# A decoder layer on 8 cores: projection in one pass, then search and attention, becomes one program with a projection in two passes

## The edit

The projection goes over the tokens twice: the first pass makes the index columns and the A columns, and stores the transposed normalised tokens in DRAM (`XT`); the second reads them back and makes the B columns, with weights that were converted in the first pass, stored (`WB`) and loaded into the same four weight tiles. The two blocks become one, and one planner orders all of it. The scores of the first `XP` = 3 search groups use the PSUM pair of the projection's transposes, so search may begin once the index keys of sequence 0 are stored; attention waits for the end of the projection. SBUF areas of the projection are used again later, so each mask is stored in DRAM (`Mask`) and comes back with the keys and values. The key buffers go from 3 to 5, the feature banks in PSUM from 3 to 2, those of the normalisation sums from 2 to 1; planner biases change.

```diff
@@ -41,10 +41,10 @@
     ([(18, 17), (9, 8)], [16]),
     ([(14, 13), (7, 6), (5, 4)], [12, 10]),
 ]
-NKV = 3
-MR = 140
-PACE = 1.052
-LATE = {"ci": -0.24, "be": -0.8, "ss": 0.36, "cd": -0.11, "aq": 0.03, "up": 0.27, "fc": 0.45, "cm": -0.81, "ca": 0.48, "sk": -0.19, "f1": 0.2, "ft": 0.02, "a1": -0.05, "fp": -0.03, "kl": -0.5}
+NKV = 5
+XP = 3
+PACE = 0.809
+LATE = {"ci": 0.22, "be": -0.38, "ss": 0.43, "cd": -0.11, "aq": 0.03, "up": 0.14, "fc": 0.45, "cm": -0.81, "ca": 0.48, "sk": -0.19, "f1": 0.35, "ft": 0.02, "fp": -0.03, "kl": 0.5, "tr": 0.24, "rt": -0.68, "bl": -0.38, "sq": 1.25, "fa": -0.28, "to": -1.13, "gd": -0.31, "vl": 0.25, "ql": -0.14, "fl": -0.77, "jq": 0.04}
 SLOW = 1.08
...
+FMA = [(4, 128 * j, 128, "qi", 128 * j, None) for j in range(2)] + [(4, 256, 64, "ki", 0, None)]
+FMA += [(0, 128 * j, 128, "Qa", 128 * j, 0) for j in range(4)] + [(1, 128 * j, 128, "Ka", 128 * j, 1) for j in range(4)]
+FMB = [(0, 128 * j, 128, "Qb", 128 * j, 2) for j in range(4)] + [(1, 128 * j, 128, "Kb", 128 * j, 3) for j in range(4)]
+TMA = [(2, "v", "Va"), (3, "g", "Ga")]
+TMB = [(2, "v", "Vb"), (3, "g", "Gb")]
...
+def project_items(NB, NG):
     NQ = NB * NG
-    fm = [(q, f) for q in range(NQ) for f in range(NF)]
-    tm = [(0, tt, j) for j in range(4) for tt in range(4)]
-    tm += [(q, tt, j) for q in range(1, NQ) for tt in range(4) for j in range(4)]
+    jm = [(s, s % NQ, f) for s in range(2 * NQ) for f in (FMA if s < NQ else FMB)]
+    tm = [(s, s % NQ, tt, f) for s in range(2 * NQ) for tt in range(4) for f in (TMA if s < NQ else TMB)]
...
+            s = k // 4
+            yield it("sp", 0.45, ("xl", k), [("xn", k - 2)] if k > 1 else [], lat=4.5)
+            yield it("act", 1.05, ("sq", k), [("xl", k), ("k1",)] + ([("tr", k - 2)] if k > 1 else []))
+            yield it("act", 0.2, ("lx", k), [("sq", k)])
+            yield it("act", 0.12, ("ex", k), [("lx", k)])
+            yield it("dve", 0.68, ("xn", k), [("ex", k)])
+            yield it("pe", SLOW * 0.47, ("tr", k), [("xn", k), ("cl0",)] + (tokens_done(s - 2) + [("xt", s - 2)] if s > 1 else []), "lA")
+            yield it("act", 0.905, ("cx", k), [("tr", k)] + (tokens_done(s - 2) + [("xt", s - 2)] if s > 1 else []), None, ("lA", ("tr", k)))
+            if k % 4 == 3:
+                yield it("sp", 0.45, ("xt", s), [("cx", k - 1), ("cx", k)], lat=5.0)
+    def reload():
+        for s in range(NQ, 2 * NQ):
+            yield it("sp", 0.45, ("xr", s), [("xt", s - NQ)] + tokens_done(s - 2) + ([("xt", s - 2)] if s - 2 < NQ else []), lat=6.5)
+    def ready(s, tt=3):
+        return [("cx", 4 * s + t) for t in range(tt + 1)] if s < NQ else [("xr", s)]
+    def weight_in(s, k):
+        return [("gd", cast_of[k]), ("gp", cast_of[k])] if s < NQ else [("w2", k)]
...
-    P = Plan({"lg": 2, "fb": 1, "pv": 1, "db": 1})
+    P = Plan({"lg": 2, "fb": 1, "pv": 1, "db": 1, "lA": 1, "pf": 2, "pt": 2, "pS": 1})
+    NG = S // 512
+    first, pj = project_streams(NB, NG)
+    jm, tm = pj["jm"], pj["tm"]
...
+    early = [m for m, (n, _, _) in enumerate(steps) if blocks[n][0] < XP]
+    gains = [n for n in range(len(jm)) if jm[n][2][5] is not None]
+    over_banks = [("jo", len(jm) - 1), ("jo", len(jm) - 2), ("to", len(tm) - 1), ("to", len(tm) - 2), ("wo", pj["tend"][NQ1 - 1]),
+                  ("jl", gains[-1]), ("jl", gains[-2]), ("rt", 31), ("cx", 4 * NQ1 - 1), ("sr", early[-1])]
+    over_all = over_banks + [("js", len(jm) - 1), ("js", len(jm) - 2), ("ts", len(tm) - 1), ("ts", len(tm) - 2)]
+    over_prep = [("tr", 4 * NQ1 - 1), ("tr", 4 * NQ1 - 2), ("wm", pj["tend"][NQ1 - 1])] + [("jm", n) for n in range(len(jm)) if jm[n][0] == NQ1 - 1 and jm[n][2][0] == 4]
+    over_tables = [("nb", 31)] + [("es", k) for k in range(28, 32)] + [("gd", len(pj["halves"]) - 1), ("gp", len(pj["halves"]) - 1)]
+    over_casts = [("gs", 9), ("gs", 10)]
...
     def score_pe():
         for m, (n, k0, h) in enumerate(steps):
             wid = min(1024, 128 * (blocks[n][2] + 1) - k0)
-            yield it("pe", SLOW * (0.1 + 0.00022 * wid), ("sk", m), [("ql", n), ("ci", n), ("kil", blocks[n][1])] + ([("ss", m - 2)] if m > 1 else []), "lg")
+            yield it("pe", SLOW * (0.1 + 0.00022 * wid), ("sk", m), [("ql", n), ("ci", n), ("kil", blocks[n][1])] + ([("ss", m - 2)] if m > 1 else []) + (over_banks if blocks[n][0] >= XP else []), "lA" if blocks[n][0] < XP else "lg")
...
-                o = mask_gone[first_of[x] + k]
-                yield it("dve", 0.13 + 0.000522 * 128 * (i + 1), ("fm", x, k), [("fx", x)] + ([att_end[o]] if o is not None else []))
+                n = first_of[x] + k
+                yield it("dve", 0.13 + 0.000522 * 128 * (i + 1), ("fm", x, k), [("fx", x)] + ([("mo", n - 2)] if n > 1 else over_prep))
+                yield it("pool", 1.05, ("mo", n), [("fm", x, k)], lat=3.5)
...
     def kv_sp():
         for v in range(len(kv)):
             old = [("aq", kv_end[v - NKV]), ("ap", kv_end[v - NKV])] if v >= NKV else []
-            yield it("sp", 0.86, ("kl", v), old + ([("al", kv[v][0])] if kv[v][1] == 0 else []), lat=4.5)
+            x, b, i = att[kv[v][0]]
+            yield it("sp", 1.3, ("kl", v), old + ([("mo", first_of[x] + mask_of[b, i][1])] if x is not None else []) + (over_all if v < NKV else []) + ([("al", kv[v][0])] if kv[v][1] == 0 else []), lat=4.5)
...
-            after = [("al", j), ("kl", kv_of[j, c])] + ([("fm",) + mask_of[b, i]] if x is not None else [("nc",)])
+            after = over_banks + [("nb", 7), ("al", j), ("kl", kv_of[j, c])] + ([("nc",)] if x is None else [])
...
-            at = (n - b * 4 * NU) * PACE
+            at = min((n - b * 4 * NU) * PACE + XP * ROUNDS, NGR * ROUNDS - 1)
...
-    P.run([consts(), out_w(), out_work(0), out_work(1),
+    P.run([consts(), att_sp(), kv_sp(), att_pv(), att_ex(), att_qk(),
+           out_w(), out_work(0), out_work(1),
+           score_sp(), score_pe(), score_act(), score_dve(),
+           *first,
            sel_dve(0), sel_dve(1), sel_act(0), sel_act(1), sel_pe(0), sel_pe(1),
-           score_sp(), score_pe(), score_act(), score_dve(),
-           att_sp(), kv_sp(), att_pv(), att_ex(), att_qk(),
            dil_sp(), dil_v(), dil_pv(), dil_ex(), dil_qk()])
-    return P, dict(groups=groups, blocks=blocks, att=att, steps=steps, chunks=chunks, chunk0=chunk0, kv=kv, kv_of=kv_of, kv_end=kv_end,
-                   att_end=att_end, mask_at=mask_at, mask_gone=mask_gone, mask_end=mask_end, mask_of=mask_of, units=units, NU=NU, tiles=tiles, step_end=step_end, end_of=end_of, first_of=first_of)
...
+    XT_d = dscr("XT", [NB * NG, 128, 8, 512], BF16).ap()
+    WB_d = dscr("WB", [4, 128, 8, 512], BF16).ap()
+    M_d = dscr("Mask", [NB, NT, 128, S], FP8).ap()
...
+        xs = [laid(areaM, 4096 * j, 4096, F32) for j in range(2)]
+        xn = [laid(areaM, 8192 + 2048 * j, 2048, BF16) for j in range(2)]
+        Wix = laid(areaM, 12288, 5184, BF16).rearrange("p (c n) -> p c n", c=8)
+        bones = laid(areaM, 17472, 256, BF16)
+        Wt = [laid(areaR, 8192 * j, 8192, BF16).rearrange("p (c n) -> p c n", c=8) for j in range(4)]
+        xnT = [laid(areaR, 32768 + 8192 * j, 8192, BF16).rearrange("p (c t) -> p c t", c=8) for j in range(2)]
...
+        mst = [laid(areaM, 4096 * j, 4096, FP8) for j in range(2)]
+        Kr = [laid(areaM, 8192 + 2048 * j, 2048, BF16) for j in range(2)] + [laid(areaR, 2048 * j, 2048, BF16) for j in range(NKV - 2)]
+        Kr = [k.rearrange("p (c k) -> p c k", c=4) for k in Kr]
+        Vr = [laid(areaM, 12288 + 2080 * j, 2080, BF16) for j in range(2)] + [laid(areaR, 2048 * (NKV - 2) + 2080 * j, 2080, BF16) for j in range(NKV - 2)]
+        Vr = [v.rearrange("p (t f) -> p t f", t=2) for v in Vr]
+        Mr = [laid(areaM, 16448 + 256 * j, 256, FP8) for j in range(NKV)]
+        at = 4128 * (NKV - 2)
...
+        pf = [pair[2][:, 0:512], pair[2][:, 512:1024]]
+        pt = [pair[1][:, 0:512], pair[1][:, 512:1024]]
+        pS = dbk
+        pTr = pair[0][:, 0:512].bitcast(BF16)
...
+                    if x is None:
+                        nm = nmc[:, 128 * (1 - i + c):128 * (2 - i + c)]
+                    else:
+                        nm = Mr[kv_of[j, c] % NKV][:, kk]
...
+                elif kind == "mo":
+                    x, b, i = blocks[n]
+                    for s, v in need(("fm", x, n - first_of[x])):
+                        e.wait_ge(s, v)
+                    e.dma_start(out=M_d[b, i, :, 0:128 * (i + 1)], in_=mst[n % 2][:, 0:128 * (i + 1)]).then_inc(sem[f"mo{n % 2}"], 16)
...
+                elif kind == "kl":
+                    j, c = kv[n]
+                    x, b, i = att[j]
+                    for s, v in need(*over_all, *([("mo", first_of[x] + mask_of[b, i][1])] if x is not None else []), *([("aq", kv_end[n - NKV]), ("ap", kv_end[n - NKV])] if n >= NKV else [])):
+                        e.wait_ge(s, v)
+                    w = min(2, i + 1 - c)
```

(157 more changed lines are left out.)

1486 lines of the change are left out of this document (654 added, 832 removed).

## The computation

```python
D_MODEL, BATCH, SEQ, HEAD_DIM, N_HEADS_A, N_HEADS_B = 1024, 16, 4096, 64, 8, 8
xn = rms_norm(x, norm_gain)
proj = einsum('bsd,de->bse', xn, w_in)
qa, ka, va, za, qi, ki, wi, qb, kb, vb, zb = split(proj, split_points)
qa, ka, qb, kb = (rms_norm per head of each)
# A, for each block of 128 queries
rel = einsum('bqhd,bsd->bqhs', qi, ki)                       # 4 index heads of 64
score = where(causal, einsum('bqhs,bqh->bqs', relu(rel), wi) * idx_scale, -inf)
top_val, top_idx = top_k(score, 256)
a_out = softmax(qa . ka[top_idx] * scale + bias_table[bucket]) @ va[top_idx]
# B: keys t - j*dilation for (window, dilation) in (128,1), (512,4), (2048,16), merged by denominators
b_out = dilated_attention(qb, kb, vb, bias_b)
x = x + concat(a_out * silu(za), b_out * silu(zb)) @ w_out
```

## Where the time went without the edit

| what | value |
| --- | --- |
| time, median of 3 runs | 5849.88 us (5812.72 to 5861.46) |
| profiled execution: own time, span | 5858.42 us, 5855.3 us |
| PE busy | 4756.1 us (81%) |
| ScalarE busy | 3931.7 us (67%) |
| VectorE busy | 3805.0 us (65%) |
| DMA, over the span | 772.92 MB, 753586 packets, of which 235168 under 512 B |
| span and mean granted TensorE clock, cores 0 to 3 (median) | 5850.5 us, 0.861 |
| span and mean granted TensorE clock, cores 4 to 7 (median) | 5710.4 us, 0.917 |

### One profiled run, no edit

How to read it: one execution, slowest core, us unless ns; L and a number is a source line. 1 busy time by engine, 2 the same in 40 slices (tenths; PEclk the granted TensorE clock), 3 DMA queues, 4 the chain that set the end, 5 groups by cost and what they waited for, 6 DMA issues and landing times.

```text
span 5855.3 us, 155403 instructions; the slowest of 8 cores (5701.9 to 5855.3 us)
## 1 busy us (share of the span) xinstructions
PE 4756.1 (81%) x59804; PEld 2641.6 (45%) x59804; DVE 3805.0 (65%) x5018; ACT 3931.7 (67%) x4786; POOL 1205.6 (21%) x1562
## 2 busy tenths in 40 slices
PE   5998888888556788878888888887888798788876
PEld 2333333333224544545555554554455454455543
DVE  3332233332278877877889887988788766688752
ACT  3455556655354588988888775657788887677753
POOL 3321222221100110121111123351222222211111
PEclk8777889988756798989888988889888889899988
DMA  7332122221220244344454566666444355765656
GB/s 226 117 99 76 65 80 80 69 79 62 88 85 22 63 140 128 104 133 127 132 144 124 153 197 218 187 190 197 117 130 126 103 138 154 236 195 155 188 161 194
DMA packets 753586, 772.92 MB, mean 132 GB/s; under 512 B 235168, under 2 KB 657216, under 8 KB 746208
## 3 DMA queue, kind: packets, MB, share of 16 engines
q1 hardware_dynamic: 661440, 485.81, 29.7%
q0 software_dynamic: 91424, 277.17, 14.0%
HBM read 587.13 MB, written 175.62 MB: 130 GB/s over the span
## 4 chain that ended last, share of the span: by engine, by line
PE 26%; DVE 17%; issue 12%; ACT 11%; DMA 5%; SPq 1%; DVEq 0%; POOL 0%; ACTq 0%; POOLq 0%
PE pair L953 7%; DVE s_lane L1120 6%; DVE s_lane L1118 4%; PE pair L969 4%; ACT s_pbuf L1061 4%; PE pair L1032 3%; DMA s_Vr<-Va 3%; ACT s_rbuf L1047 3%; ACT s_lane L1056 3%; PE pair L974 3%; PE pair L1002 2%; PE pair L985 2%; PE pair L994 2%; DVE s_score L1096 2%; ACT s_turns L1065 2%
## 5 line engine op out<-in xcount | busy, mean ns | idle before, releaser
L1061 ACT ACTIVATE s_pbuf<-pair 128x1024 bf16<-128x1024 f32 x1056 | 1062.1, 1023 | 462.5 <-PE pair L974 421.0
L1056 ACT ACTIVATE s_lane<-s_score,s_cand 128x1664 fp8e5<-128x1664 f32 (+7 forms) x496 | 1031.4, 2080 | 105.4 <-DVE s_cand L1152 86.6
L1118 DVE TENSOR_SCALAR s_lane<-s_score,s_cand 128x3328 uint8<-128x3328 f32 (+10 forms) x682 | 981.5, 1439 | 47.9 <-DVE s_cand L1152 2.1
L1120 DVE TENSOR_SCALAR s_lane<-s_score,s_cand 128x3200 uint8<-128x3200 f32 (+10 forms) x682 | 933.8, 1369 | 0.0
L953 PE MATMUL pair<-s_lane,s_ident 128*128 128x64 f16 x24924 | 928.2, 202 | 5.6 <-DVE s_lane L1120 3.2
L953 PEld LDWEIGHTS pair<-s_lane,s_ident 128*128 128x128 bf16 x24924 | 879.8, 104 | 23.3 <-issue 16.3
L1233 POOL DMA_DIRECT2D Bres<-s_turns x384 | 418.9, 1091 | 2076.6 <-ACT s_turns L1069 1023.3
L969 PE MATMUL pair<-s_ident,s_masks 128*128 128x512 bf16 x2100 | 711.5, 414 | 146.8 <-DMA s_Vr<-Va 58.3
L1096 DVE SCALAR_TENSOR_TENSOR s_score<-s_rbuf,s_wi_all,s_score 128x1024 f32<-128x1024 f32 (+7 forms) x624 | 688.6, 1112 | 149.8 <-ACT s_rbuf L1047 119.1
L1047 ACT ACTIVATE s_rbuf<-pair 128x1024 f32<-128x1024 f32 (+7 forms) x624 | 534.7, 887 | 287.3 <-PE pair L941 259.8
L612 PE MATMUL pair<-s_xnT,s_W 128*128 128x512 bf16 (+1 forms) x2432 | 653.8, 425 | 10.7 <-DVE s_fst L740 9.2
(11 more groups left out here) (110 smaller groups left out, 5449.7 us busy)
## 6 DMA issues: line engine op xcount, KB each, us to landing
s_Vr<-Va SPq DMA_DIRECT2D x512, 260.0 KB, 4.2
s_Kr<-KaT SPq DMA_DIRECT2D x512, 256.0 KB, 3.3
Bres<-s_turns POOLq DMA_DIRECT2D x384, 130.0 KB, 3.8
s_turns<-Bres POOLq DMA_DIRECT2D x192, 260.0 KB, 4.7
s_xs<-x SPq DMA_DIRECT2D x64, 512.0 KB, 4.4
s_xf<-x POOLq DMA_DIRECT2D x64, 512.0 KB, 6.2
out<-s_xf POOLq DMA_DIRECT2D x64, 512.0 KB, 4.5
s_turns<-Vb SPq DMA_DIRECT2D x384, 65.0 KB, 3.0
```

Source lines behind the costliest of these rows:

```text
L1056: e.activation(out=lane[x % 2][:, at:at + w].bitcast(FP8), in_=score[x % 2][:, c0:c0 + w], func=ACTF.Sign, bias=cand[x % 2][:, k:k + 1].bi ...
L1061: e.activation(out=pbuf[n % 2][:], in_=lg[aplan.slot("lg", ("aq", n))][:], func=ACTF.Exp, scale=0.125).then_inc(sem2["ae"], 1)
L1118: i = e.tensor_scalar(out=o, in0=score[x % 2][:, c0:c0 + w], scalar1=T, scalar2=None, op0=ALU.is_ge)
L1120: i = e.tensor_scalar(out=o, in0=score[x % 2][:, c0:c0 + w], scalar1=T, scalar2=60.0, op0=ALU.is_ge, op1=ALU.add)
```

## Measured

The kernel now needs 7.1% less time.

The changed kernel took 5422.83 us (median of 4 runs, 5405.1 to 5508.39) where the kernel before took 5855.67 us (median of 4): ratio 0.929, interval 0.9205 to 0.9374. By this measure the kernel before took 5711 us (21 dies over all comparisons, 5698 to 5738) and the changed one 5379 us (8 dies, 5345 to 5410): 332 us less, a ratio of 0.942. The rest of the 0.929 is not the change.

The account below looks back on a forecast made before the run. TensorE was taken as nearest to a bound, sharing the limit with VectorE in search and attention. 1,591 us at 88% is 1,810; 3,165 at 87% is 3,640; together 5,450, with better clock 5,430 us, range 5,250 to 5,660.

Parts of the forecast that it names:

- the sign: Whole kernel: faster with chance 0.88, within 1% 0.05, slower 0.07.
- the sum: Whole kernel: TensorE's projection part, 1,810 us, and the remainder, 3,640 us, together 5,450 us; with better clock 5,430 us.
- The handover: Between projection and search: the stretch with TensorE busy 72 of 120 us at a clock of 0.68 goes.
- The moved work: Three search groups of sequence 0 go under the projection: 600 us of VectorE and 285 us of TensorE.
- TensorE's share afterwards: After the projection: with VectorE relieved, TensorE busy 87% instead of 83%, so 3,165 us of work take 3,640 us.
- TensorE's time itself: Whole kernel: TensorE's work before the change is 4756 us in all, 1,306 us of it before 1,580 us.
- Masks and tokens through DRAM: DMA: some 66 MB more at a share of 0.44 to 0.58, behind five key buffers, off the path.
- The rival: Projection: with two feature banks, chains queue behind compares and counts, 2,050 us; whole kernel 5,950 us; slower 0.07.

## Afterwards

### Why the prediction was right: the sign and the size held, by terms that were off both ways

The forecast was 5,430 us; measured were 5422.83 us. That the change gains, and that it does so by closing idle time, is borne out. The steps of the sum hold less well than the total. It had TensorE busy 4,756 us at 87 to 88%; measured at full clock were some 4,440 us at 82 to 83%. Too much work and too little idle time cancelled, so that the total came within 10 us is luck.

**What gained.** No single part did. Counted by the mean span of a die at full clock, the 332 us (5711 to 5379) are 122 us for the search under the projection, 95 us for the new biases of the planner, and 115 us for the rest, the projection in two passes, five key buffers and masks in DRAM. They were taken back one after another: without search ahead of the projection's end the kernel took 5501 us; with the old biases too, 5596. Taken back alone in the changed kernel, five buffers instead of three are worth 119 us (5498 against 5379), about as much as the whole rest, and loading the masks costs 46 us (5333 without). The changed kernel itself took 5350 us in one comparison and 5389 in another, so each part may be off by some 30 us, and the cost of the mask loads most of all; the parts need not add up in another order.

**Where the overlap gained.** Not under the projection, where TensorE's idle time rose from 185 to 245 us, but behind it. Without the search ahead TensorE is busy 254 of the 440 us behind the projection (before: 239), at a clock of 0.72, because attention has no masks to work with yet (16 matmuls add one in that stretch); with it 340, at 0.94, with 308 such matmuls. That is 86 of the 92 us of idle time that the overlap saves in all; the rest of the program gives as much as the projection loses. A further 33 us are TensorE's busy time, with the higher clock. The handover that the forecast gave to the new structure is closed by the search, not by joining the two blocks.

**The moved work.** "The change moves the first three search groups under the projection", 600 us of VectorE and 285 us of TensorE. The trace has 42 of their 93 rounds there, 363 us more of VectorE and about 120 us more of TensorE (1317.6 on core 5 against 1198.5 on core 4 before). The step overlooked that the second pass leaves TensorE hardly a gap: it was busy 396.8 of its last 400 us, at a clock of 1.00 (2.4 GHz), and the planner gives a tie to the projection, which stands earlier in its list. Putting the search first there gave nearly the split that was forecast, the projection's end at 1,781 us (1,810 predicted) and the rest in 3,697 us (3,640 predicted), with 614 us more of VectorE under the projection, and a slower kernel, 5480 us. Even there the end came by other terms, 1,448 us of TensorE at 81% and not 1,591 at 88%. The forecast priced another order than the one that was built.

**TensorE's share afterwards.** "With VectorE relieved I expect 87% where it was 83%." The 83% is 3,150 of 3,800 us from 1,900 us on, while the sum uses it for all that follows the projection, where it was 80% (3,420 of 4,275 us). On cores at full clock it went from 79% to 81% while the search lasts and is 80% behind it, and VectorE is busy 84% during the search (2811 of 3363 us; 80% before): what is left of the search is no less dense than before, only shorter. VectorE is relieved when the search is over; there the DMA share is 0.87, and whether that is what holds TensorE at 80% was not tried.

**TensorE's time itself.** The sum carried 4,756 us over from a core at a mean clock of 0.861. At full clock the same matmuls took 4,532 us before and 4,444 us after, on cores at 0.918 and 0.943. The 1,306 us that it put before 1,580 us were 1,336 (an error of little weight, as both parts have nearly the same share). The stretch in which the second block starts up, where TensorE was busy 72 of 120 us at 0.68, is milder, 90 of 120 us at 0.84 on the same core. But of the 427 us from 5,850 to 5,423 about 95 are the low clock of one die in the runs of before, and only 332 us the kernel's. Taking TensorE's total from that die made a term too large by some 220 us at the start (4,756 less 4,532), and the hopeful shares of busy time made up for it.

**Masks and tokens through DRAM "off the path".** A miss of 46 us (17 us when measured from the 5350 us). The traffic grew by 76 MB (772.92 to 849.36), 66 were forecast. A mask load is 32 KB in rows of 256 bytes and takes 4.8 us from issue to landing (median, core 3) where the 256 KB of keys ahead of it take 4.3 to 4.4; TensorE waited 50.3 us for masks and keys, 24.7 us without masks. The Trainium skill, "DMA: Bandwidth & Descriptors", section "Specifications", asks for at least 512 B in a transfer for line rate. The trace agrees as far as it goes: an eighth of the bytes, in rows of half that size, landed no sooner. As the mask load is issued behind the two others on one queue, a part of its 4.8 us may be waiting for them.

**Terms that were missing.** The sum had no price for the biases (95 us), for the buffers (119 us) or for a shorter projection: without any search in it, its last matmul falls at 1352 us instead of 1460, with the same 5826 matmuls. About 45 us of this are the biases (with the old ones the projection's last matmul came at about 1397 us) and 63 us the structure.

**The rival** (with two feature banks in PSUM instead of three, the work on each waits for the search, and the projection takes 2,050 us) fell: TensorE waited 65 us in all for VectorE to empty the two banks, and the projection ended at 1,563 us with search in it.

### What to carry to other kernels

Ask not which engine is idle on average under a stage but in which part of it, and what the moved work will leave behind. Both passes of the projection had an idle VectorE. With search in the first alone, the kernel took 5379 us; with search laid ahead of the second as well, that pass, in which TensorE had been busy 95%, grew from 576 to 765 us, and the kernel took 5480 us (the pacing of B was not fitted to it). What made the first part pay was not a gap under the projection but the one behind it, which the masks made early could fill. When a large restructuring comes with retuned biases and more buffers, give them a term of their own; here the overlap was 122 of 332 us. And take the sum's terms from a core at undisturbed clock, and the shares from all of the stretch to which they are applied.

### What the runs showed of the hardware

- The granted clock was lower where TensorE was idle more. Before, on a core at full clock, 1580 to 1780 us ran at 0.69 with TensorE busy 121 of 200 us; after, the projection's last 400 us, busy 99%, at 1.00, on all eight cores at once.
- VectorE and ScalarE were not slowed by a busier DMA: compares took 1439 ns before and 1441 after (mean), exponentials 1023 both times, with DMA traffic up from 132 to 157 GB/s. DMA latency did rise: loads of x for the output took 6.2 us before and 7.4 after (medians, core 3). In the last 400 us after, at a DMA share of 0.87, they took 9.2 (core 4), in the last 204 us before, at 0.63, 6.8 (core 4).
